# Two RMS norms as per-token scales behind the transposes and projections

### Which function is being tuned?

```python
def _rms(x, g):
    y = xf * lax.rsqrt(jnp.mean(xf * xf, axis=-1, keepdims=True) + EPS)
    return (y * g.astype(jnp.float32)).astype(x.dtype)
...
def _memory_block(...):
    h = _rms(x, ln_g)
    q = _rms((h @ w_mq).reshape(b, s_len, MEM_HEADS, MEM_HEAD_DIM), q_g)
    ...                      # softmax(q k^T / sqrt(d)) v = o
    return x + o @ w_mo

def _peer_block(...):
    h = _rms(x, ln_g)
    q = (h @ w_q).reshape(b, s_len, PEER_HEADS, 2, PEER_QUERY_DIM // 2)
    sc = jnp.einsum('bshpd,hpkd->bshpk', q, sub_keys)
    s_top, i_top = lax.top_k(sc, PEER_TOPK)      # per half
    ...                      # 16 x 16 candidate pairs, top 16 again: s_fin, e_idx
    gate = jax.nn.softmax(s_fin, axis=-1)
    act = jnp.einsum('tkd,td->tk', peer_u[ii], hh)
    w = gg * jax.nn.gelu(act)
    return x + jnp.einsum('tk,tkd->td', w, peer_v[ii])
```

### What does the change do?

The transposes of the memory queries read the residual itself, and those of the experts read the residual times the gain. The reciprocal roots go elsewhere: into the square and the head norm of the memory queries; into the exponential of the gates and the first tile's GELU; and for the second tile into its rows, by one ScalarE pass during the dot products. The order of the routing's scores per token is not altered by a positive scale. Of the experts' transposes, blocks 0 to 11 stand between and behind the chunks of the projection before. The squares of the last chunk go between stores of transposed rows, and the roots and reciprocals of the memory queries behind the weight splits of their projection.

```diff
@@ ScalarE @@
-            def square_chunk(c, s):
+            def square_chunk(c, s, scales=None):
...
+                    if scales is not None:
+                        act.wait_ge(norm_ready, 2 * 2 + t + 1)
+                    nc.scalar.activation(sq[:, t, :], ps[:, 2 * (c % 2) + t, :], ACT.Square,
+                                         scale=1.0 if scales is None else scales[:, t:t + 1]).then_inc(sq_ready, 1)
...
             store_keys(3)
-            square_rows(2, 3, hh)
-            root_rows(2)
-            store_rowsT_hi(2, 2)
+            store_rowsT_hi(2, 2, 0, 8)
+            square_rows(2, 3, hh[:, :, 3 * CW:4 * CW])
+            store_rowsT_hi(2, 2, 8, KT)
             u = first_unit(C_MQ)
             split_w(u + 4, u + 11)
-            square_chunk(C_MQ, 5)
+            root_rows(2)
+            square_chunk(C_MQ, 5, rr[:, 2, :])
...
-            for i in range(4):
-                square_rows(3, i, ffn_junk)
+            square_rows(3, 0, stage)
+            square_rows(3, 1, stage)
+            store_rowsT(3, hT, None, 0, 8)
+            square_rows(3, 2, stage)
+            store_rowsT(3, hT, None, 8, KT)
+            square_rows(3, 3, stage)
             root_rows(3)
-            store_rowsT(3, hT, None)
...
-                                     ACT.Exp).then_inc(gexp, 1)
+                                     ACT.Exp, scale=rr[:, 3, t:t + 1]).then_inc(gexp, 1)
...
-                nc.scalar.activation(acts[:, 0:SLOTS], acts[:, 0:SLOTS], ACT.Gelu_apprx_tanh).then_inc(gelued, 1)
+                nc.scalar.activation(acts[:, 0:SLOTS], acts[:, 0:SLOTS], ACT.Gelu_apprx_tanh,
+                                     scale=rr[:, 3, 0:1]).then_inc(gelued, 1)
...
+            act.wait_ge(norm_ready, 2 * 4)
             for g in range(AHEAD - 1, GROUPS):
                 store_turned(g)
+                if g == AHEAD + 2:
+                    nc.scalar.activation(hh[:, 1, :], hh[:, 1, :], ACT.Copy, scale=rr[:, 3, 1:2]).then_inc(hh1_scaled, 1)
@@ VectorE @@
+            def invert(n):
+                for t in range(TT):
+                    dve.wait_ge(norm_rms, 2 * n + t + 1)
+                    st.link(V.reciprocal(rr[:, n, t:t + 1], rr[:, n, t:t + 1]))
+                    dve.sem_inc(norm_ready, 1)
...
-            def norm_chunk(par, sqn, s):
+            def norm_chunk(par, sqn, s, scales=None):
...
                     st.link(V.reciprocal(ssh[:, t, :], ssh[:, t, :]))
+                    if scales is not None:
+                        st.link(V.tensor_scalar(ssh[:, t, :], ssh[:, t, :], scales[:, t:t + 1], None, ALU.mult))
...
-            sum_squares(2)
-            norm(2, xa, hh)
             u = first_unit(C_MQ)
             split_w(u + 3, u + 4)
             store_rowsT_lo(2, 2)
+            sum_squares(2)
             split_w(u + 4, u + 11)
-            norm_chunk(0, 5, ST_MQ)
+            invert(2)
+            norm_chunk(0, 5, ST_MQ, rr[:, 2, :])
...
+                if c == C_MO + 3:
+                    store_rowsT(3, hT, None, 0, 8)
                 add_chunk(c, col)
                 if c == C_MO:
                     dve.wait_ge(ffg_in, 16)
-                if c == C_MO + 3:
-                    sum_squares(3)
-                for t in range(TT):
-                    st.mark(V.tensor_tensor(hh[:, t, col:col + CW], xa[:, t, col:col + CW], ffn_gain[:, col:col + CW], ALU.mult))
-            norm(3, hh, hh)
-            store_rowsT(3, hT, None)
+                    dve.wait_ge(chunk_ss, 8)
+                for t in range(TT):
+                    V.tensor_tensor(hh[:, t, col:col + CW], xa[:, t, col:col + CW], ffn_gain[:, col:col + CW],
+                                    ALU.mult).then_inc(ffn_rows, 1)
+            store_rowsT(3, hT, None, 8, KT)
+            sum_squares(3)
+            invert(3)
+            dve.wait_ge(ffn_rows, 8)
@@ TensorE @@
             def transpose_rows(n, src, k0, k1):
 
-                if k0 == 0:
+                if k0 == 0 and n < 2:
                     pe.wait_ge(norm_ready, 2 * n + 2)
                 for k in range(k0, k1):
+                    if n >= 2 and k % 4 == 0:
+                        pe.wait_ge(x1_ready if n == 2 else ffn_rows, k // 2 + 2)
...
             pe.wait_ge(keys_stored, 4)
-            transpose_rows(2, hh, 0, KT)
+            transpose_rows(2, xa, 0, KT)
...
             for c in range(C_MO, C_MO + 4):
                 units(c, 0, 2, 0, 2)
-            transpose_rows(3, hh, 0, KT)
+                if c > C_MO:
+                    transpose_rows(3, hh, 4 * (c - C_MO - 1), 4 * (c - C_MO))
+            transpose_rows(3, hh, 12, KT)
```

More of the change, by code:

```diff
@@ L268, in build @@
         x_again = sem("x_again")
+        ffn_rows, hh1_scaled = sem("ffn_rows"), sem("hh1_scaled")
         x1_ready, keys_T, keys_stored = sem("x1_ready"), sem("keys_T"), sem("keys_stored")
@@ L509, in square_rows @@
                     act.wait_ge(x1_ready, 8 * (n - 2) + 2 * i + t + 1)
-                    nc.scalar.activation(junk[:, t, i * CW:(i + 1) * CW], xa[:, t, i * CW:(i + 1) * CW], ACT.Square,
+                    if n == 3 and i:
+                        act.wait_ge(chunk_ss, 8 + 2 * (i - 1) + t + 1)
+                    nc.scalar.activation(junk[:, t, :], xa[:, t, i * CW:(i + 1) * CW], ACT.Square,
                                          accum_out=ssc[:, n - 2, t, i:i + 1]).then_inc(chunk_ss, 1)
@@ L517, in root_rows, with store_rowsT_hi @@
                                          scale=1.0 / D).then_inc(norm_rms, 1)
-            def store_rowsT_hi(n, gain):
-                for k in range(KT):
+            def store_rowsT_hi(n, gain, k0=0, k1=KT):
+                for k in range(k0, k1):
                     if k % 2 == 0:
@@ L525, in store_rowsT_hi, with store_rowsT @@
                                          scale=gains[:, gain, k:k + 1]).then_inc(rows_hi, 1)
-            def store_rowsT(n, dst, gain):
-                for k in range(KT):
+            def store_rowsT(n, dst, gain, k0=0, k1=KT):
+                for k in range(k0, k1):
                     if k // 2 % 2 == 0:
@@ L543, in square_chunk @@
                         act.wait_ge(ssq_ready, 2 * (s - 1) + t + 1)
-                    nc.scalar.activation(sq[:, t, :], ps[:, 2 * (c % 2) + t, :], ACT.Square).then_inc(sq_ready, 1)
+                    if scales is not None:
+                        act.wait_ge(norm_ready, 2 * 2 + t + 1)
+                    nc.scalar.activation(sq[:, t, :], ps[:, 2 * (c % 2) + t, :], ACT.Square,
+                                         scale=1.0 if scales is None else scales[:, t:t + 1]).then_inc(sq_ready, 1)
                     act.wait_ge(ssq_ready, 2 * s + t + 1)
@@ L718, in _ @@
                     store_keys(c - C_OUT - 1)
-                    square_rows(2, c - C_OUT - 1, hh)
+                    square_rows(2, c - C_OUT - 1, hh[:, :, (c - C_OUT - 1) * CW:(c - C_OUT) * CW])
                 split_w(u + 8, u + 12)
             store_keys(3)
-            square_rows(2, 3, hh)
-            root_rows(2)
-            store_rowsT_hi(2, 2)
+            store_rowsT_hi(2, 2, 0, 8)
+            square_rows(2, 3, hh[:, :, 3 * CW:4 * CW])
+            store_rowsT_hi(2, 2, 8, KT)
             u = first_unit(C_MQ)
             split_w(u + 4, u + 11)
-            square_chunk(C_MQ, 5)
+            root_rows(2)
+            square_chunk(C_MQ, 5, rr[:, 2, :])
             split_w(u + 11, u + 12)
@@ L855, in _ @@
                     act.wait_ge(sfin_ready, 2)
+                    act.wait_ge(hh1_scaled, 1)
                     make_rows(0)
```

### What did one profiled run look like?

One profiled execution on the slowest core, in us unless ns is written; L12 is line 12 of the kernel. 1 busy time (PEld: TensorE's weight loads), 2 busy tenths in 40 slices (PEclk: granted clock), 3 DMA queues, 4 the chain that ended last, 5 costly groups with the idle time before them and its releaser, 6 DMA issues.

```text
span 2120.7 us, 20563 instructions
## 1 busy us (share of the span) xinstructions
PE 1728.1 (81%) x7557; PEld 1401.4 (66%) x7557; DVE 1502.0 (71%) x2113; ACT 726.9 (34%) x1279; POOL 725.2 (34%) x528
## 2 busy tenths in 40 slices
PE   7999999999999998899688852342427999999970
PEld 6888877888888877787677742332325666666650
DVE  5556354554566655489999989999997666666678
ACT  5444445555554545201232237884431000000000
POOL 0000000000000000055566777767565445444456
PEclk9999899999999998999899985555558999999995
DMA  7555444655665554299999999999897999999999
GB/s 251 197 180 179 140 155 143 222 184 197 191 226 191 188 198 141 78 398 372 372 411 420 420 421 422 421 412 420 323 399 276 409 410 407 408 410 409 409 383 339
DMA packets 183636, 643.24 MB, mean 303 GB/s; under 512 B 21090, under 2 KB 21746, under 8 KB 149874
## 3 DMA queue, kind: packets, MB, share of 16 engines
q0 software_dynamic: 74944, 408.45, 48.0%
q1 hardware_dynamic: 108418, 233.42, 31.4%
q10 hardware_dynamic: 176, 0.07, 0.0%
HBM read 639.80 MB, written 2.10 MB: 303 GB/s over the span
## 4 chain that ended last, share of the span: by engine, by line
PE 43%; DMA 21%; DVE 21%; POOL 6%; ACT 5%; issue 3%; DVEq 0%; ACTq 0%; POOLq 0%
PE ps L1401 35%; DMA late<-in_peer_v,rope 18%; DVE late L1279 10%; POOL late L437 6%; PE ps L1617 3%; DVE resid L1362 2%; DMA late<-in_peer_u,mask 2%; PE ps L1656 1%; ACT att L839 1%; PE ps L1423 1%; ACT stage L839 1%; PE ps L1434 1%; ACT normed L795 1%; ACT att L846 1%; DVE att L1329 1%
## 5 line engine op out<-in xcount | busy, mean ns | idle before, releaser
L1401 PE MATMUL ps<-weight_parts,rowsT_parts 128*128 128x512 f32 x3264 | 755.0, 392 | 1.4 <-DVE rowsT_parts L1143 1.4
L1401 PEld LDWEIGHTS ps<-weight_parts,rowsT_parts 128*128 128x128 f32 x3264 | 611.4, 188 | 128.7 <-DVE rowsT_parts L1143 1.8
L891 DVE TENSOR_TENSOR weight_parts<-weight_ring,weight_parts 128x1024 fp32r<-128x1024 f32 x272 | 331.1, 1225 | 336.6 <-ACT weight_parts L485 335.8
L1703 PE MATMUL ps<-normed,late 128*128 128x512 f32 x1024 | 439.8, 593 | 0.7 <-ACT late L814 0.7
L485 ACT ACTIVATE weight_parts<-weight_ring 128x1024 fp32r<-128x1024 f32 x272 | 286.9, 1060 | 370.8 <-PE ps L1401 370.2
L1703 PEld LDWEIGHTS ps<-normed,late 128*128 128x128 f32 x1024 | 302.7, 296 | 137.3 <-ACT late L814 0.9
L1279 DVE CUSTOM_DVE_ANT_0 late<-late,normed 128x2048 f32<-128x2048 f32 x159 | 357.9, 2286 | 8.8 <-DMA late<-in_peer_u,expert_idx 5.5
L437 POOL DMA_INDIRECT late<-in_peer_v,rope x256 | 263.1, 1028 | 261.7 <-DVE resid L1362 238.6
L437 POOL DMA_INDIRECT late<-in_peer_u,expert_idx x128 | 211.0, 1648 | 245.9 <-DVEq L1219 114.8
L437 POOL DMA_INDIRECT late<-in_peer_u,mask x128 | 243.6, 1903 | 94.1 <-DVE tri L1279 58.2
L1362 DVE SCALAR_TENSOR_TENSOR resid<-late,tri,resid 128x1024 f32<-128x1024 f32 x128 | 164.5, 1285 | 89.9 <-DMA late<-in_peer_v,rope 89.8
(11 more groups left out here) (235 smaller groups left out, 1271.1 us busy)
## 6 DMA issues: line engine op xcount, KB each, us to landing
weight_ring<-in_w_in SPq DMA_DIRECT2D x88, 1024.0 KB, 5.0
normed<-in_peer_v SPq DMA_DIRECT2D x128, 512.0 KB, 6.8
weight_ring<-in_w_out SPq DMA_DIRECT2D x16, 1024.0 KB, 5.1
weight_ring<-in_w_peer_q SPq DMA_DIRECT2D x13, 1024.0 KB, 5.6
weight_ring<-in_w_mkv SPq DMA_DIRECT2D x8, 1024.0 KB, 5.0
weight_ring<-in_w_fox_up SPq DMA_DIRECT2D x8, 1024.0 KB, 5.0
weight_ring<-in_w_ret_up SPq DMA_DIRECT2D x8, 1024.0 KB, 5.0
weight_ring<-in_w_mq SPq DMA_DIRECT2D x4, 1024.0 KB, 5.2
```

What stands on the lines that cost most here:

```text
L891: V.tensor_tensor(ws[:, 1, n % NRING], raw[:, n // 2 % NRING, n % 2 * KU:(n % 2 + 1) * KU], ws_hi[:, n % NRING], ALU.subtract).then_inc(lo ...
L1401: ins = T.matmul(ps[:, 2 * par + t, :], hTs[:, rp, k0 + KU * i + kk, t * P:(t + 1) * P], ws[:, wp, n % NRING, kk, :], start=i == 0 and kk ...
L1703: ins = T.matmul(ps[:, 2 * t + b, :], wide0[:, i // 64, :, i % 64] if t == 0 else wide1[:, :, i], vdense[i % NVD][:, b * CW:(b + 1) * CW], ...
```

### How fast was the old version?

| | |
|---|---|
| time, median of 3 runs | 2126.12 us (2121.34 to 2127.64) |
| the profiled execution | 2122.54 us, span 2120.7 us |
| TensorE (PE) busy | 1728.1 us (81%) |
| VectorE (DVE) busy | 1502.0 us (71%) |
| ScalarE (ACT) busy | 726.9 us (34%) |
| 802 to 824 us, projection of the memory queries | PE busy 22.00 of 22 us |
| 845 to 867 us, memory's output projection | PE busy 21.98 of 22 us |
| 867 to 880 us, the experts' norm | PE busy 7.15 of 13 us |
| 1060 to 1400 us, dot products with gathered rows | DVE busy 325.18, ACT 169.78 of 340 us |

### Faster or slower?

The kernel needs nearly the same time, 0.42% less.

The kernel after took 2117.74 us (median of 15 runs, 2111.33 to 2120.49) against 2123.79 us before (15 runs, 2120.62 to 2132.2). The medians differ by 6.05 us (a ratio of 0.9972), the means by 8.4 us (0.9960). The recorded ratio over all the runs is 0.9958, 95% interval 0.9946 to 0.997, which is 8.9 us of 2123.79, and between 6.4 and 11.5 us.

A forecast was written before the change was run, and what follows sets the result against it. TensorE was taken to bound the kernel up to the experts' gather, VectorE and DMA the gather stages behind; 2.6 us at the memory queries plus 4.0 at the experts' norm gave 6.6 us less: 2119.5 us, range 2114 to 2124.

The forecast's parts named there:

- both of its terms: Net gains of 2.6 us at the memory queries and 4.0 us at the experts' norm, together 6.6 us.
- The gain passes through the stages behind: From the gather of the experts on, stages bound by VectorE and DMA simply begin earlier.
- The feared way to a slower kernel: Interleaved transposes wait for VectorE, the ScalarE pass delays turned rows, the gather loses more than won: 2128 us; slower 0.05.
- mostly idle: Scaling the second tile's rows is one ScalarE pass in a stretch where that engine is mostly idle.
- The scales in the exponential and the GELU: Scales put into the gates' exponential and the first tile's GELU cost nothing.
- The experts' norm: forecast 4.0 us: After the memory's output projection, the last transposes end at 874.2 instead of 878.4; gain stated as 4.0 us.
- 1.4 us for 8 transposes: At the experts' norm, the 8 transposes beside the last add and its multiplies take 1.4 us.
- the wait ahead of the first 8: After the experts' last chunk, a 0.6 us wait for the first gain multiply, until 870.4.
- The memory queries: forecast 4.25 us earlier: Behind the output projection, transposes start at about 792.05 instead of 796.30, needing only residual sums and stored keys.
- set by the stores alone: At the memory queries, the stores that pace the transposes stay the same.
- the part given back: At the query projection's end, head norms come 1.25 us later, plus two small operations of about 0.2 us each.

### Why was the prediction right, and where a term was mis-sized?

The forecast was 2119.5 us, 6.6 us less than before; measured were 2117.74 us and, by the ratio of 0.9958, 8.9 us less (6.05 by the medians). The mechanism was right and both of its terms were too small. That the time itself came within 1.8 us owes something to luck: the forecast started from 2126.12 us, the median of 3 runs, and the median of 15 was 2123.79; from there the same terms would have given 2117.2.

**The main cause: two waits of TensorE for a norm are gone, and with them the slow clock behind them.** The waits were forecast rightly, the clock was not thought of. Before, TensorE stood still for 5.60 us at the memory queries and 5.87 us at the experts, while ScalarE and VectorE summed squares, took roots and scaled 128x2048 rows. With the scales behind the transposes, the work from the last store of keys to the experts' query projection took 77.77 us instead of 86.98: 9.21 us less (8.58 in a second profile of the kernel after). With the memory part of the change alone the first stretch of it, up to the memory's output projection, was 3.74 us shorter; with the experts' part alone the second one was 5.47 us shorter; together 9.21. (Over both stretches these two kernels saved 3.22 and 5.30 us, as the clock in the stretch that they left alone varied.) In each of the two kernels the other wait stood as before, 5.87 and 5.60 us.

**The gain passes through the stages behind.** Right, as far as profiles show it. From the experts' query projection to the start of the last stage it took 737.75 us before and 737.74 after; that they agree so closely is chance, as a second profile of the kernel after had 739.83 and those of its variants 736.19 to 738.60. The last stage showed 504.7 us before and 507.8 after, but 502.2 when the kernel after was profiled again, and 504.1 to 504.7 with one half of the change. The feared way to a slower kernel, in which the added ScalarE pass over 128x2048 rows delays the dot products, did not come about: the pass took 2.00 us and ran at 1078 us. ScalarE was called mostly idle there, and that was loosely read: it was busy for 169.78 of 340 us before. The scales in the exponential and the GELU were forecast to cost nothing; each of these operations took 0.40 us instead of 0.31.

**The experts' norm: forecast 4.0 us, measured 5.5.** The mechanism was right (16 transposes ahead of the last chunk, 8 beside the last add, 8 behind it), the price of the transposes was not. I took 1.4 us for 8 transposes, from the 5.55 us that 32 took before, and the wait ahead of the first 8 as 0.6 us. (The forecast's own rows give 878.4 - 874.2 = 4.2 us, not 4.0.) That row of 5.55 us was taken at a granted clock of 0.64, a mean over TensorE's two levels, 0.50 (1.2 GHz) and 1.00 (2.4 GHz), behind a wait of 5.87 us. In the kernel after, 8 transposes hold up the next product by 0.6 to 0.9 us, at a clock of 1.00, because TensorE comes to them straight from products or from waits of 0.5 to 1.5 us. The proof is the kernel before with its wait filled by 48 transposes of the identity: its norm was no earlier, the clock was 1.00, the 32 transposes took 3.71 us, and the stretch from the output projection to the query projection fell from 33.32 to 31.48 us. In the kernel after the waits are 0.49 + 1.45 us instead of 5.87 (3.93 us less), and from their starts to what follows them the 32 transposes take 3.60 us instead of 5.39 (1.79 less); the groups of products between them show 0.23 us more. That is the 5.49 us: 3.93 of waiting, and 1.8 of clock.

**The memory queries: forecast 4.25 us earlier, less 1.65 given back, net 2.6; measured net 3.1 to 3.7.** The transposes started 4.41 us earlier relative to the last store of keys. I held their own length, up to the start of the projection, to be set by the stores alone; it fell from 6.00 to 5.27 us, at a clock of 1.00 instead of 0.53. That makes 5.14 us instead of 4.25. That the 0.73 us are clock too is likely but not shown, as the clock's share was tested at the experts' norm only. Of the part given back, the forecast had the square start 1.38 us later (at 824.4 instead of 823.02) and the head norms 1.25; measured behind the start of the projection, they were 1.25 and 1.03 us later. With roots and reciprocals moved ahead of the weight splits, the square's delay vanished. The whole loss between the start of the projection and the logits was 2.03 us instead of 1.65: the 1.03, the extra operation with 0.27 and 0.26 us, and the last four transposes, which took 1.11 us instead of 0.66, at half clock; this last piece was not in the forecast. So 5.14 - 2.03 = 3.11 us were won when the logits started. The rest differs between profiles (49.94 and 50.55 us against 53.66 up to the memory's output projection) with the clock at which the logits ran: 5.21 us for them in the one, 6.37 in the other, 6.65 before.

**What hardly mattered.** The transposes between the chunks, which look like the bolder half of the experts' part, are not where the gain comes from. With all 32 behind the last chunk the stretch took 26.95 us against 27.83, and the kernel 2112.24 us, no slower than the kernel after.

### What carries over to other kernels?

Where a per-row scale stands ahead of a transpose and a projection, and the engine that does them stands still for it, move it behind them: the reduction then runs beside the matrix work, and only the last small consumer waits for it. Take the cost of short TensorE work from rows at the clock at which it will run: here the transposes behind waits of 5.60 and 5.87 us had mean clocks of 0.53 and 0.64, and removing or filling the wait made them faster too. And place the late scale's own small operations ahead of the last long one in the engine's queue: here two reciprocals behind a weight split held the square back by 1.25 us and the logits by 1.04. Moving transposes ahead between products won nothing, since both run on TensorE and the last add waits for the end of the products.

### What was not expected of the hardware?

Transposes alone held TensorE's clock at its upper level: through 5.40 us of nothing but float32 transposes of the identity, a pause of 0.64 us and 3.71 us of further transposes, the granted clock stayed 1.00, and they went at 0.11 to 0.12 us each. Behind a wait of 5.87 us with nothing issued, the same transposes ran at a mean of 0.64: at 0.50 (1.2 GHz) from 872.8 to 876 us, and at 1.00 (2.4 GHz) from 877 us. The Trainium skill, page "TensorE: Matmul & The Clock Gate", section "What's actually happening", has the gate pass one of two rates according to how busy TensorE has been lately; the trace agrees, with 1.00 in the 22 us of each projection, and 0.50 for 5 us of the logits where the roots and reciprocals were moved ahead of the weight splits. The same page, section "Part 4: PE-mode transpose", says that the full rate doesn't engage for its transpose mode. Here the measurement of float32 transposes differs, and it decides: 1.00 throughout. (The trace names them MATMUL; whether the mode that the page means was on, it doesn't show.)

The clock behind a stretch of mixed short work is not the same in each execution of one kernel: the 16 logit products behind the memory queries' norm took 5.21 us in one profile of the kernel after and 6.37 us in the other, which moved the start of the memory's output projection by 0.6 us. In the one the granted clock was 0.50 for their first 3 us, in the other for their first 5.
